# Two column blocks side by side in the first round behind two norms

### What is the reference?

```python
    u = layer_norm(u, ln_g, ln_b)          # over 2048 features, per token
    u = jax.nn.silu(u)
    u = u @ w_out + b_out                  # "out2": 2048 x 2048
    h = h + rms_norm_2(u, norm_mix_post)   # the post norm
    f = rms_norm_2(h, norm_ffn_pre)
    f = (jax.nn.silu(f @ w_gate) * (f @ w_up)) @ w_down   # "glu0": gate and up, first 2048 of 5632 columns
    h = h + rms_norm_2(f, norm_ffn_post)
```

### Which lines change?

In the first round of out2 and of glu0 the two column blocks are walked side by side: for each kt the pairs of block 0 and then those of block 1. The units come in the order block 0, block 1 for each four kt; the last four kt are done one block after the other. The conversions of units 4 and 5 of that round now stand in the middle of the norm on ScalarE and VectorE, since their slots come free only with the work of both blocks. All four banks of `gp` are now in use from the first kt, so the first two tiles of r behind the post norm are summed in r itself and no longer in banks of `gp`, and the copies back are gone. The squares for the next norm (`post_squares`) stand behind the conversions of units 6, 7 and 8; before, they stood behind those of units 4 to 7.

```diff
 @block.sync
+            def side_by_side(phase, wa, ca, wb, cb):
+                n0 = at[phase][1]
+                for u in range(4):
+                    load(n0 + 2 * u, 2 * u % RING, wa[:, 4 * u:4 * u + 4, ca:ca + HPW])
+                    load(n0 + 2 * u + 1, (2 * u + 1) % RING, wb[:, 4 * u:4 * u + 4, cb:cb + HPW])
...
-            panels("out2", W["conv_w_out_2"], 4, 0)
+            side_by_side("out2", W["conv_w_out_2"], 0, W["conv_w_out_2"], HPW)
+            panels("out2", W["conv_w_out_2"], 4, 0, first_it=1)
...
 @block.tensor
+            def side_by_side(phase, M, ready):
+                hp0, n0 = at[phase]
+                def block(u, j, k):
+                    n, slot = n0 + 2 * u + j, (2 * u + j) % RING
+                    if k == 0:
+                        pe.wait_ge(lo_ready, n + 1)
+                        if u == 0:
+                            pe.wait_ge(evacuated, XSLOTS + hp0 + j - 1)
+                    kt = 4 * u + k
+                    for m in range(2):
+                        c = k * HPW + m * P
+                        bank = gp[:, 2 * j + m, :]
+                        nc.tensor.matmul(bank.rearrange("p (a t) -> p a t", a=2), whi[:, slot, c:c + P], both_parts(M, kt),
+                                         start=kt == 0, stop=False)
+                        done = nc.tensor.matmul(bank[:, T:2 * T], wlo[:, slot, c:c + P], M[:, kt, 0:T],
+                                                start=False, stop=kt == KT - 1)
+                    if k == 3:
+                        done.then_inc(unit_used, 1)
...
+                for u in range(3):
+                    for k in range(4):
+                        ready_for(4 * u + k)
+                        for j in range(2):
+                            block(u, j, k)
+                for j in range(2):
+                    for k in range(4):
+                        if j == 0:
+                            ready_for(12 + k)
+                        block(3, j, k)
...
-            body("out2", 0, A, (ln_ready, 0, 4), single=True)
+            side_by_side("out2", A, (ln_ready, 0))
...
-            body("glu0", 0, A, (r_ready, 48, 4), {3: [lambda: pe.wait_ge(first_kept, 2)]}, single=True)
+            side_by_side("glu0", A, (r_ready, 48))
             body("glu0", 1, A, (r_ready, 48, 4), {1: [lambda: column_sums(5)]})
...
 @block.scalar
+            def hi_of(phase, *which):
+                n0 = at[phase][1]
+                for i in which:
+                    take_hi(n0 + i, n0 // RING + i // RING, i % RING)
...
                 nc.scalar.activation(part(A, 0, 2 * c, 2), ln_home(c), ACT.Copy).then_inc(ln_hi, 2)
+                if c == 3:
+                    hi_of("out2", 4, 5)
...
+            hi_of("out2", 6, 7, 8, 9)
+            take_cross(hp0, 0, n0 + 7, bias=lambda m: col("b_out", m))
+            hi_of("out2", 10)
+            take_cross(hp0 + 1, 1, n0 + 8, bias=lambda m: col("b_out", 2 + m))
+            hi_of("out2", 11)
+            apply_gain(U, "mix_post", 4, 0, 1)
...
                 act.wait_ge(post_gained, 2 * h)
                 nc.scalar.activation(part(A, 0, 2 * h, 2), gained_r(h), ACT.Copy).then_inc(r_hi, 2)
-            for m in range(2):
-                nc.scalar.activation(r[:, m, :], first_r[m], ACT.Copy).then_inc(first_kept, 1)
+                if h == 3:
+                    hi_of("glu0", 4, 5)
...
-            squares = {u: [lambda h=h: post_squares(h) for h in (2 * u, 2 * u + 1)] for u in range(4)}
-            body("glu0", 0, none, squares)
+            for u in range(3):
+                hi_of("glu0", 6 + u)
+                post_squares(2 * u)
+                post_squares(2 * u + 1)
+            hi_of("glu0", 9)
+            take_cross(hp0, 0, n0 + 7)
+            post_squares(6)
+            hi_of("glu0", 10)
+            post_squares(7)
+            take_cross(hp0 + 1, 1, n0 + 8)
+            hi_of("glu0", 11)
...
 @block.vector
+            def first_add(m):
+                nc.vector.tensor_tensor(U[:, m, :], U[:, m, :], post_rstd, ALU.mult).then_inc(first_scaled, 1)
+                dve.wait_ge(first_scaled, m + 1)
+                nc.vector.tensor_tensor(r[:, m, :], r[:, m, :], U[:, m, :], ALU.add).then_inc(first_sum, 1)
+            dve.wait_ge(gained, 1)
+            first_add(0)
             post_scale(1)
-            for m in range(2):
-                nc.vector.tensor_tensor(first_r[m], U[:, m, :], post_rstd, ALU.mult).then_inc(first_scaled, 1)
-                dve.wait_ge(first_scaled, m + 1)
-                nc.vector.tensor_tensor(first_r[m], first_r[m], r[:, m, :], ALU.add).then_inc(first_sum, 1)
             first_low(0)
+            first_add(1)
             post_scale(2)
             first_low(1)
...
                 post_low(h - 2)
-            dve.wait_ge(lo_ready, at["glu0"][1] + RING)
+                if h == 5:
+                    dve.wait_ge(lo_ready, at["glu0"][1] + RING)
+                    lo_of("glu0", 4, 5)
...
+            lo_of("glu0", 6, 7, 8, 9)
+            add_up(hp0, 0, first[:, 0:2, :])
+            lo_of("glu0", 10)
+            add_up(hp0 + 1, 1, first[:, 2:4, :])
+            lo_of("glu0", 11)
```

More of the change, by code:

```diff
@@ L181, in two_block_kernel @@
         post_rstd = xp[:, 1, 0:T]
-        first_r = [gp[:, 2, 0:T], gp[:, 3, 0:T]]
         token_diag = var[:, 0:T]
@@ L280, in two_block_kernel @@
         post_normed, post_sq, post_gained = sem("post_normed"), sem("post_sq"), sem("post_gained")
-        first_scaled, first_sum, first_kept = sem("first_scaled"), sem("first_sum"), sem("first_kept")
+        first_scaled, first_sum = sem("first_scaled"), sem("first_sum")
         half_crossed, half_added, half_squared = sem("half_crossed"), sem("half_added"), sem("half_squared")
@@ L316, in panels, with pairs @@
                         panel(n0 + 8 * it + 4 * j, 0, w, row0, KT, col0 + (2 * it + j) * HPW)
-            def pairs(phase, wa, ca, wb, cb, its):
+            def pairs(phase, wa, ca, wb, cb, its, first_it=0):
                 n0 = at[phase][1]
-                with sp.Fori(0, its) as it:
+                with sp.Fori(first_it, its) as it:
                     panel(n0 + 8 * it, 0, wa, 0, KT, ca + it * HPW)
                     panel(n0 + 8 * it + 4, 0, wb, 0, KT, cb + it * HPW)
+            def side_by_side(phase, wa, ca, wb, cb):
[3 more added lines that the diff above has]
+                    load(n0 + 2 * u + 1, (2 * u + 1) % RING, wb[:, 4 * u:4 * u + 4, cb:cb + HPW])
             def half_panels(phase, w):
@@ L370, in _ @@
                              W["conv_w_in_2"][:, k0:k0 + 8, ds((2 * it + j) * P + (u % 2) * D, P)])
-            panels("out2", W["conv_w_out_2"], 4, 0)
+            side_by_side("out2", W["conv_w_out_2"], 0, W["conv_w_out_2"], HPW)
+            panels("out2", W["conv_w_out_2"], 4, 0, first_it=1)
             for rnd, n in enumerate((8, 8, 6)):
-                pairs(f"glu{rnd}", W["ffn_w_gate_2"], rnd * D, W["ffn_w_up_2"], rnd * D, n)
+                if rnd == 0:
+                    side_by_side("glu0", W["ffn_w_gate_2"], 0, W["ffn_w_up_2"], 0)
+                pairs(f"glu{rnd}", W["ffn_w_gate_2"], rnd * D, W["ffn_w_up_2"], rnd * D, n, first_it=rnd == 0)
                 if rnd == 0:
@@ L443, in body, with ready_for @@
                          single=single and j == 0, hi_first=hi_first, mid=mid if j == 0 else None)
+            def side_by_side(phase, M, ready):
[16 more added lines that the diff above has]
+                        done.then_inc(unit_used, 1)
+                def ready_for(kt):
+                    if kt < 2:
+                        pe.wait_ge(ready[0], ready[1] + kt + 1)
+                    elif kt % 2 == 0:
+                        pe.wait_ge(ready[0], ready[1] + kt + 2)
+                for u in range(3):
[8 more added lines that the diff above has]
+                        block(3, j, k)
             def column_sums(k):
@@ L1171, in _, with out2 @@
                 nc.scalar.activation(part(A, 0, 2 * c, 2), ln_home(c), ACT.Copy).then_inc(ln_hi, 2)
+                if c == 3:
+                    hi_of("out2", 4, 5)
             hp0, n0 = at["out2"]
-            def out2(it, first=False):
+            hi_of("out2", 6, 7, 8, 9)
[4 more added lines that the diff above has]
+            apply_gain(U, "mix_post", 4, 0, 1)
+            def out2(it):
                 for j in range(2):
@@ L1179, in out2 @@
                     take_cross(hp0 + 2 * it + j, j, n + 4, bias=lambda m: col("b_out", 4 * it + 2 * j + m))
-                    if not first or j:
-                        apply_gain(U, "mix_post", 4, 2 * it + j - 1, 1)
-            out2(0, True)
+                    apply_gain(U, "mix_post", 4, 2 * it + j - 1, 1)
             with act.Fori(1, 3) as it:
@@ L1210, in _ @@
                 act.wait_ge(first_sum, m + 1)
-                nc.scalar.activation(part(A, 0, m, 1), first_r[m].unsqueeze(1), ACT.Copy, scale=col("ffn_pre", m)).then_inc(r_hi, 1)
```

(39 more changed lines are left out.)

### What did one profiled run look like?

How to read it: one execution, slowest core, us unless ns; L and a number is a source line. 1 busy time by engine, 2 the same in 40 slices (tenths; PEclk the granted TensorE clock), 3 DMA queues, 4 the chain that set the end, 5 groups by cost and what they waited for, 6 DMA issues and landing times. The chain is left out here.

```text
span 2555.1 us, 43004 instructions
## 1 busy us (share of the span) xinstructions
PE 2530.6 (99%) x14677; PEld 2231.3 (87%) x14677; DVE 1736.8 (68%) x2097; ACT 1263.3 (49%) x1587; POOL 456.6 (18%) x290
## 2 busy tenths in 40 slices
PE   9999999999999999999999999999999999999998
PEld 8888888888888888888888899988788888888887
DVE  7578875587765665665677889984766556655665
ACT  5456555554544444444445555455644444444444
POOL 5034410002100000000011368962400000000001
PEclk9999999999999999999999999999999999999999
DMA  7655555665566666566555655536466656656554
GB/s 233 185 171 175 164 180 183 197 193 179 190 190 188 185 192 188 181 197 188 189 181 190 187 166 165 165 98 200 148 193 197 199 183 189 188 189 189 180 184 162
DMA packets 475057, 466.38 MB, mean 183 GB/s; under 512 B 14521, under 2 KB 449203, under 8 KB 474803
## 3 DMA queue, kind: packets, MB, share of 16 engines
q1 hardware_dynamic: 474432, 464.97, 58.8%
q10 hardware_dynamic: 546, 0.38, 0.1%
HBM read 463.20 MB, written 2.10 MB: 182 GB/s over the span
## 5 line engine op out<-in xcount | busy, mean ns | idle before, releaser
L1317 DVE TENSOR_TENSOR wlo<-stage,whi 128x1024 fp32r<-128x1024 f32 x809 | 1023.4, 1279 | 672.7 <-ACT whi L782 667.0
L421 PE MATMUL gp<-A,whi 128*128 128x512 f32 x4224 | 1407.7, 394 | 6.2 <-DVE A L1768 2.9
L782 ACT ACTIVATE whi<-stage 128x1024 fp32r<-128x1024 f32 x874 | 914.7, 1057 | 954.9 <-PE gp L424 622.4
L424 PE MATMUL gp<-A,wlo 128*128 128x256 f32 x3456 | 970.3, 281 | 0.0
L421 PEld LDWEIGHTS gp<-A,whi 128*128 128x128 f32 x4224 | 788.2, 188 | 183.1 <-issue 6.5
L424 PEld LDWEIGHTS gp<-A,wlo 128*128 128x128 f32 x3456 | 652.3, 189 | 0.0
L421 PE MATMUL gp<-B,whi 128*128 128x512 f32 x1536 | 534.6, 392 | 0.6 <-issue 0.6
L424 PE MATMUL gp<-B,wlo 128*128 128x256 f32 x1536 | 430.3, 280 | 0.0
L421 PEld LDWEIGHTS gp<-B,whi 128*128 128x128 f32 x1536 | 287.4, 187 | 65.3 <-issue 1.0
L424 PEld LDWEIGHTS gp<-B,wlo 128*128 128x128 f32 x1536 | 290.3, 189 | 0.0
L1946 POOL TENSOR_TENSOR sq<-r 128x512 f32 (+1 forms) x32 | 42.9, 1342 | 805.4 <-DVE r L1582 755.9
(11 more groups left out here) (311 smaller groups left out, 1941.0 us busy)
## 6 DMA issues: line engine op xcount, KB each, us to landing
stage<-in_w_in SPq DMA_DIRECT2D x160, 512.0 KB, 4.5
stage<-in_w_up SPq DMA_DIRECT2D x128, 512.0 KB, 3.8
stage<-in_w_down SPq DMA_DIRECT2D x128, 512.0 KB, 4.0
stage<-in_ffn_w_gate SPq DMA_DIRECT2D x88, 512.0 KB, 4.5
stage<-in_ffn_w_up SPq DMA_DIRECT2D x88, 512.0 KB, 4.4
stage<-in_ffn_w_down SPq DMA_DIRECT2D x88, 512.0 KB, 4.6
stage<-in_conv_w_in SPq DMA_DIRECT2D x64, 512.0 KB, 4.0
stage<-in_w_o SPq DMA_DIRECT2D x32, 512.0 KB, 4.4
```

Source lines behind the costliest of these rows:

```text
L421: nc.tensor.matmul(bank.rearrange("p (a t) -> p a t", a=2), hi, both_parts(M, kt), start=first, stop=False)
L424: done = nc.tensor.matmul(bank[:, T:2 * T], lo, M[:, kt, 0:T], start=False, stop=last)
L782: nc.scalar.activation(unit_homes(n, slot)[0], stage[:, slot, :], ACT.Copy).then_inc(hi_ready, 1)
L1317: nc.vector.tensor_tensor(lo, stage[:, slot, :], hi.bitcast(F32), ALU.subtract).then_inc(lo_ready, 1)
```

### How long did it take before?

| what | value |
|---|---|
| median of 3 runs | 2557.49 us (2557.3 to 2558.45) |
| the profiled execution's own time | 2556.9 us |
| its span | 2555.1 us |
| PE busy | 2530.6 us, 99% |
| DVE, ACT, POOL busy | 1736.8 us (68%), 1263.3 us (49%), 456.6 us (18%) |
| one `take_hi` on ACT (L782), mean | 1057 ns |
| one `take_lo` on DVE (L1317), mean | 1279 ns |
| layer norm to the second column block | about 1700 to 1720 us |
| post norm to `column_sums(5)` | about 1798 to 1838 us |

### What happened to the run time?

The kernel needs nearly the same time, 0.14% more.

The changed kernel takes 2562.11 us (median of 22 runs), the kernel before 2558.47 us (median of 22 runs beside them). The ratio is 1.0014 with a 95% interval of 1.0008 to 1.0020: 3.6 us slower, between 2.0 and 5.1 us. The difference lies under 0.2%, and the time inside the predicted range. One of the 22 runs took 3571.67 us at a granted clock of 0.653; the comparison leaves it out.

What follows compares the result with a forecast made beforehand. TensorE, busy for 99% of the span, was taken to bound the kernel. The terms -1.2 and +3.1 us (earlier start included) gave +1.9 us, plus a little for the clock: 2559.8 us, range 2556.0 to 2562.8 us.

Steps and rivals of the forecast that it cites:

- The gain at the layer norm: Behind the layer norm, two tiles side by side last 2.8 us, so the norm keeps ahead of TensorE: 1.2 us gained.
- split of the old loss: Of 3.0 us lost behind the layer norm, about 1.6 us to half clock and some 1.4 us to slow tiles.
- The start behind the post norm: Behind the post norm, TensorE starts about 0.7 us earlier, since the first tile no longer queues behind the second on VectorE.
- The squares late and no slack at the sums: After the post norm, squares 3.2 us later; GpSimd's additions end at 1840.5, TensorE idles some 4 us, hook 3.1 us later.
- a little for the clock: An unsized addition to the +1.9 us sum, for a clock that may fall in TensorE's new idle.
- The way to the other side: GpSimd's additions turn out quicker or start no later; gains of 1.2 and 0.7 us stay whole, for 2555.6 us.

### Why was the prediction right?

The prediction was 2.3 us slower, within 0.2%: 2559.8 us from a median of 2557.49 us. The measured difference is 3.6 us, with an interval of 2.0 to 5.1 us. The measured time of 2562.11 us also holds about 1 us by which the kernel before itself took longer in the comparison (2558.47 us). The main cause of the outcome: walking the two blocks side by side behind the post norm makes ScalarE's squares for the next norm start 3.3 us later, GpSimd's eight additions (17.4 us) end that much later, and the matmul on their sum, which had stood exactly at their end, waits. TensorE idles 3.59 us there and then runs at half clock. With that matmul two units later and all else as changed, the kernel takes 2557.28 us against 2558.63 us of the kernel before, ratio 0.9994 (0.9985 to 1.0003), where the change has 1.0014 (1.0008 to 1.0020).

**The gain at the layer norm: right.** The forecast was that two tiles of the norm would feed 2.8 us of matmuls instead of 1.39 us, so that TensorE no longer waits for tiles, for 1.2 us. The trace shows 1.45 us from the norm's factor to the end of out2, and 0.94 us in a kernel that has only this half of the change; the times of that kernel (2557.53 us, ratio 0.9996, 0.9987 to 1.0005) can't tell the gain from nothing. The 27 pairs behind the first five took 10.52 us before and 9.46 us with the change, where 27 times 0.347 is 9.4 us: 1.1 us of waits are gone, and no wait is left between the round's first matmul and its end. The other 0.4 us come from the start and the first five pairs, which took 3.57 us before and 3.24 us with the change, for the most part at half clock. That part is luck: how long the half clock lasts differs between executions, and with this half of the change alone it lasted for six pairs. The forecast's split of the old loss, 1.6 us of half clock and 1.4 us of slow tiles, was less sound than its gain. The first block's 32 pairs took 14.09 us before, and 14.08 and 14.10 us in two more kernels with that round unchanged, though about eight pairs ran at half clock there: the tiles set the pace of that block, whatever the clock. Two conversions stood in the middle of the norm on ScalarE and VectorE, and the slack of twice the work per tile covered them.

**The start behind the post norm: right.** The first tile no longer queues behind the second on VectorE. The first matmul came 3.31 us after the factor, 4.13 before: 0.8 us for a forecast of 0.7. What the forecast left out is a new wait of 0.83 us at the start of the second round, for the addition on VectorE that frees the first block's banks. The idle at the sums hides it here.

**The squares late and no slack at the sums: right in size, partly wrong in its account.** Forecast were 3.2 us for the squares; measured from the factor they start at 19.51 us instead of 16.20, 3.31 us later. The forecast had ScalarE wait 1.7 us for the first unit to be used; it waited 0.17 us. In its place ScalarE arrives 0.94 us later at that point, and the four tile pairs behind the conversions take 0.7 us longer, most of it a wait for GpSimd (0.61 us). The errors of the parts cancelled, so the close total is in part luck. The sums came 37.70 us after the factor instead of 34.58, +3.12 us for a forecast of +3.1. TensorE came to them 34.11 us after the factor, 0.5 us earlier than before and not 0.9, and idled 3.59 us for a forecast of some 4.

**What the idle does to the clock: the term that was mis-sized.** The sum gave "a little for the clock", 0.4 us; it measured 1.5 us. The windows of the changed kernel (busy us and count per engine, then PEclk, the granted clock):

```profile
1836.00:1841.00 5.00, 1.96 (x12) 1.48 (x10) 3.00 (x2) 1.39 (x2) 4.71 (x3) 1.00 0.75 243
1841.00:1843.00 2.00, 1.45 (x4) 1.19 (x5) 0.00 (x0) 0.00 (x0) 0.49 (x1) 0.58 0.67 205
1843.00:1845.00 2.00, 2.00 (x8) 1.68 (x7) 0.00 (x0) 0.00 (x0) 0.00 (x0) 0.57 0.27 94
1845.00:1850.00 5.00, 5.00 (x31) 4.38 (x30) 1.79 (x3) 1.06 (x1) 0.00 (x0) 1.00 0.00 0
```

TensorE stands still until 1841.55, and then PEclk is 0.58 and 0.57: most of those four microseconds ran at 1.2 GHz and not at 2.4. From 1845 it is full again. The way from the sums to ScalarE's next conversion took 5.53 us instead of 4.03. With only the post norm's half of the change it was 5.65 us behind an idle of 3.58 us; with the squares made late in the unchanged kernel it was 4.02 us behind an idle of 1.26 us (1839.13 to 1840.39), and the clock stayed at full:

```profile
1841.00:1843.00 2.00, 2.00 (x13) 1.73 (x12) 0.54 (x1) 0.00 (x0) 0.00 (x0) 1.00 0.69 235
```

So a wait of 1.3 us cost itself, and one of 3.6 us cost itself and 1.5 us more. The Trainium skill, "TensorE: Matmul & The Clock Gate", section "Why this matters for your kernels", advises against long idle gaps between bursts of matmuls in the middle of a kernel. The trace agrees: the clock fell behind the gap of 3.59 us and not behind the one of 1.26 us.

With the measured value in place of each term the sum is -1.45 + 3.12 + 1.50 = +3.2 us.

**The way to the other side did not come about.** It was that the additions on GpSimd turn out quicker or start no later. They started 3.3 us later and took 17.44 us for 17.60. But they can be quicker: with only the squares made late in the unchanged kernel two of eight took 1.29 and 1.33 us, and the chain 16.17 us.

### What carries over to other kernels?

Before giving TensorE a better order at one place, follow the chains that start from the same engines and end in a later matmul: here ScalarE's conversions moved ahead of its squares, and 30 us behind the first matmul a side chain of 17 us came to an end exactly where TensorE wanted it. A place with no wait in the profile can still have no slack; compare the time at which its input is ready with the time at which it is used. Where such a chain is pushed back, move its consumer back too: two units were enough here. The idle that this avoids can count for more than its length: the one of 3.6 us also brought the clock down, which cost 1.5 us more.

Side by side also has a price of its own: both blocks end close together, and the round behind them waits for the first block's banks, 0.8 us here.

### What did the runs show of the hardware?

GpSimd's addition of two 128x512 tiles in SBUF took 1.26 to 1.30 us behind the post norm of the kernel before, where VectorE's instructions read one operand from PSUM. In the chain of eight most took 2.1 us, one every 2.2 us. The long ones stood beside VectorE's subtractions that read both operands from SBUF. In the unchanged kernel with only its squares made later, one addition of the chain began just before such a subtraction. The first line is of two additions in a row (shortest, median and longest in ns, then the starts of both), the second is the subtraction:

```profile
L2112 POOL TENSOR_TENSOR acc<-acc,work x2: 1290/1690/2090, 1832.4 to 1834.6; 128x512 f32<-128x512 f32 x2
...
1834.75 2.23 DVE L1317 TENSOR_TENSOR wlo<-stage,whi 128x1024 fp32r<-128x1024 f32 x1 [1.43 <-ACT whi L782]
```

The addition that began at 1834.6 took 1.29 us, and it was the subtraction that took 2.23 us instead of 1.23. The same shows where the change moved the first two tiles of r from PSUM into SBUF. VectorE in the changed kernel, behind the post norm:

```profile
1805.62 0.42 DVE L1851 TENSOR_TENSOR r<-r,work 128x256 f32<-128x256 f32 x1
...
1806.72 1.52 POOL L2195 TENSOR_TENSOR r<-r,work 128x512 f32<-128x512 f32 x1 [2.05 <-DVE work L1836]
...
1807.47 1.05 DVE L1851 TENSOR_TENSOR r<-r,work 128x256 f32<-128x256 f32 x1
```

The same addition took 0.42 us alone and 1.05 us while GpSimd's ran, from 1806.72 to 1808.24. The Trainium skill, "SBUF — State Buffer", section "Who interferes with whom", says that a VectorE instruction with two SBUF inputs contends with a GpSimd instruction that reads SBUF, that the pair of ports they share is an exclusive lock, and that the order of issue decides which of them is blocked. The trace agrees: GpSimd's addition, the first of the two to start, ends at 1808.24, and VectorE's, begun at 1807.47, only at 1808.52. So this chain beside a busy VectorE took not 8 times 1.3 us but 8 times 2.2 us, and its end depends on what VectorE does meanwhile (16.17 us where two additions were short, 17.6 us where none was).
